# Clearing the expert output rows during the input projection, with K and V stored three tiles later

**Trace summary.** One profiled execution on the slowest core, in us unless ns is written; L12 is line 12 of the kernel. 1 busy time (PEld: TensorE's weight loads), 2 busy tenths in 40 slices (PEclk: granted clock), 3 DMA queues, 4 the chain that ended last, 5 costly groups with the idle time before them and its releaser, 6 DMA issues.

```text
span 1083.1 us, 19546 instructions
## 1 busy us (share of the span) xinstructions
PE 1051.1 (97%) x8052; PEld 684.3 (63%) x8052; DVE 448.0 (41%) x1100; ACT 272.8 (25%) x594; POOL 130.3 (12%) x167
## 2 busy tenths in 40 slices
PE   7999999999999999999999999999999999997987
PEld 6899999999967767888744433444434444443323
DVE  5414546233167657888864421212211111111156
ACT  7212221110137863323121111111111111111114
POOL 1001211002100000000112111121111112021010
PEclk9999999999999999999999999999999999999999
DMA  8216776234144206113999999999999999999987
GB/s 256 79 39 159 167 189 162 70 119 137 60 137 156 83 28 275 40 78 126 397 369 410 407 419 420 420 418 422 419 418 420 418 419 418 419 418 419 422 341 310
DMA packets 111133, 294.73 MB, mean 272 GB/s; under 512 B 43874, under 2 KB 68602, under 8 KB 86146
## 3 DMA queue, kind: packets, MB, share of 16 engines
q1 hardware_dynamic: 61634, 245.00, 56.9%
q0 software_dynamic: 14960, 40.03, 10.7%
q10 hardware_dynamic: 34448, 8.42, 3.5%
HBM read 276.38 MB, written 32.07 MB: 285 GB/s over the span
## 4 chain that ended last, share of the span: by engine, by line
PE 81%; DMA 7%; SPq 7%; DVE 3%; issue 1%; ACT 1%; DVEq 0%; POOLq 0%; ACTq 0%
PE psum L1292 15%; PE psum L916 9%; PE psum L918 8%; PE psum L917 8%; PE psum L1350 7%; SPq L782 6%; PE psum L1306 5%; PE psum L1050 3%; DMA expert_w<-in_w_up 3%; PE psum L1052 3%; PE psum L1051 3%; PE psum L1333 2%; PE psum L1276 2%; DMA y_tile<-y_rows 2%; PE psum L1001 1%
## 5 line engine op out<-in xcount | busy, mean ns | idle before, releaser
L1292 PE MATMUL psum<-expert_w,xT 128*64 128x512 f32 x512 | 228.9, 600 | 8.3 <-DMA expert_w<-in_w_up 8.1
L1294 PE MATMUL psum<-expert_w,xT 128*64 128x512 f32 x512 | 229.0, 600 | 0.0
L916 PE MATMUL psum<-h_hi,w_hi 128*128 128x344 f32 (+2 forms) x576 | 185.8, 323 | 3.0 <-DVE h_lo L1826 3.0
L918 PE MATMUL psum<-h_hi,w_lo 128*128 128x344 f32 (+2 forms) x576 | 184.0, 319 | 0.0
L917 PE MATMUL psum<-h_lo,w_hi 128*128 128x344 f32 (+2 forms) x576 | 183.9, 319 | 0.0
L1292 PEld LDWEIGHTS psum<-expert_w,xT 128*64 128x64 f32 x512 | 69.1, 138 | 145.6 <-issue 143.1
L1350 PE MATMUL psum<-expert_w,hT 128*64 128x512 f32 x512 | 116.9, 598 | 0.9 <-DVE hT L2425 0.9
L916 PEld LDWEIGHTS psum<-h_hi,w_hi 128*128 128x128 f32 x576 | 108.2, 188 | 5.4 <-DVE h_lo L1826 3.9
L917 PEld LDWEIGHTS psum<-h_lo,w_hi 128*128 128x128 f32 x576 | 108.3, 188 | 0.0
L918 PEld LDWEIGHTS psum<-h_hi,w_lo 128*128 128x128 f32 x576 | 108.2, 188 | 0.0
L2413 DVE TENSOR_TENSOR hid<-psum,silu_gate 64x512 f32<-64x512 f32 x32 | 21.8, 683 | 197.5 <-ACT silu_gate L1665 187.1
(11 more groups left out here) (335 smaller groups left out, 1383.2 us busy)
## 6 DMA issues: line engine op xcount, KB each, us to landing
expert_w<-in_w_gate SPq DMA_DIRECT2D x64, 1024.0 KB, 24.9
expert_w<-in_w_up SPq DMA_DIRECT2D x64, 1024.0 KB, 28.2
expert_w<-in_w_down SPq DMA_DIRECT2D x64, 1024.0 KB, 28.2
w_raw<-in_w_in SPq DMA_DIRECT2D x24, 512.0 KB, 5.3
y_tile<-y_rows SPq DMA_DIRECT2D x16, 512.0 KB, 13.0
kv<-in_cache_k POOLq DMA_DIRECT2D x24, 256.0 KB, 5.1
kv<-in_cache_v POOLq DMA_DIRECT2D x24, 256.0 KB, 4.7
x_tile<-in_x_prompt SPq DMA_DIRECT2D x8, 512.0 KB, 5.4
```

The source lines that it names most:

```text
L916: mm(ps, wh[:, k, :], h_hi[:, k, cols], start=(k == 0), stop=False)
L918: ins = mm(ps, wl[:, k, :], h_hi[:, k, cols], start=False, stop=(k == KD - 1))
L1292: mm(bank(0)[0:HEAD, :], xT[:, k, 0:HEAD], up[:, k, :], start=(k == 0), stop=(k == KD - 1), skip_group_check=True)
L1294: ins = mm(bank(0)[HEAD:P, :], xT[:, k, 0:HEAD], gate[:, k, :], start=(k == 0), stop=(k == KD - 1), skip_group_check=True)
```

**Starting point.**

| | before |
|---|---|
| median of 3 executions | 1087.75 us (1085.33 to 1090.65) |
| profiled execution, its own time | 1085.33 us |
| its span in the profile | 1083.1 us |
| TensorE busy | 1051.1 us (97%) |
| VectorE / ScalarE / GpSimd busy | 448.0 / 272.8 / 130.3 us |
| DMA, mean | 272 GB/s |
| chain that ended last | PE 81%, DMA 7%, SyncE's queue 7%, DVE 3% |

**Reference program.**

```python
def _mix_in(h, w_in):
    proj = h @ w_in                    # 1024 -> q, k, v, b, c, hv of 512 columns each
    q, k, v, b, c, hv = jnp.split(proj, [...], axis=-1)
    return q.reshape(shp), k.reshape(shp), v.reshape(shp), b, c * hv

qp, kp, vp, bp, up = _mix_in(_rmsnorm(hp, norm_mix), w_in)
attn_p = _combine([_branch_prompt(qp, kp, vp, d) for d in (1, 4, 16)])
attn_s = _combine([_branch_sample(qs, kk, vv, d, w_buf) for d in (1, 4, 16)])   # over cache_k, cache_v
conv_p, st_p = _short_conv(up, zeros, conv_w)
hp = hp + _mix_out(attn_p, bp * conv_p, ...)
f = _moe(tok, ...)                     # top-1 of 4 groups, top-2 of 8 experts in it
y_prompt = _rmsnorm(hp + f, norm_final)
# outputs: y_prompt, y_sample, k_prompt = kp, v_prompt = vp, and the sample and conv states
```

**Modification.** SyncE issues the nine clearing DMAs right after the load of projection weight tile 14 (`TURN_AT + 1`, the tile b0), and no longer behind the loads of `w_out`. ScalarE issues the stores of K tile i at the end of projection tile v_i, three tiles later than before, and those of V tile m at the end of projection tile 12 + m (c0, u0, b0, c1), also three tiles later. The counts of `blocks_turned` that ScalarE waits for name the same transposed tiles as before. Everything else is left as it was.

```diff
--- before.py
+++ after.py
@@ -546,6 +546,7 @@
         SCORE_AT = 5
         TURN_AT = SCORE_AT + NS
         MASK_AT = TURN_AT + 3
+        CLEAR_AT = TURN_AT + 1
         VALUES_AT = len(tiles) - 6
 
         def values_after(t):
@@ -722,6 +723,9 @@
             sp.dma_start(a["conv_sample_old"], a["state_conv"][:, 1, :]).then_inc(out_misc, 16)
             for t in range(3, len(tiles)):
                 load_win(t)
+                if t == CLEAR_AT:
+                    for c in range(NT):
+                        sp.dma_start(y_d[P * c:P * c + rows(c), :], a["zeros"][0:rows(c), :]).then_inc(y_cleared, 16)
                 if t == MASK_AT:
                     sp.wait_ge(scored, NS + 1)
                     sp.wait_ge(sample_turned, 1)
@@ -755,8 +759,6 @@
                 if k >= 4:
                     sp.wait_ge(wo_ready, k - 3)
                 sp.dma_start(wo_raw[k % 4], a["w_out"][k * P:(k + 1) * P, :]).then_inc(wo_in[k % 4], 16)
-            for c in range(NT):
-                sp.dma_start(y_d[P * c:P * c + rows(c), :], a["zeros"][0:rows(c), :]).then_inc(y_cleared, 16)
             sp.wait_ge(pv_done, LAST_FAR)
             sp.dma_start(gffn, a["norm_ffn"].partition_broadcast(P)).then_inc(router_in, 16)
             sp.dma_start(wr, a["w_router"]).then_inc(router_in, 16)
@@ -1519,11 +1521,11 @@
                     ins.then_inc(act_emptied, 1)
                 if n < 2 or (kind, i) not in tiles:
                     continue
-                m = tiles.index((kind, i)) - MA - 1
+                if kind == "v":
+                    store_turned(k_turned, "k_prompt", i, i + 1, kn_out)
+                m = tiles.index((kind, i)) - 3 * MA
                 if 0 <= m < MA:
-                    store_turned(k_turned, "k_prompt", m, m + 1, kn_out)
-                elif MA <= m < 2 * MA:
-                    store_turned(v_turned, "v_prompt", m - MA, m + 1, v_out)
+                    store_turned(v_turned, "v_prompt", m, MA + m + 1, v_out)
                 if tiles.index((kind, i)) == VALUES_AT + NS // 2 - 1:
                     act.wait_ge(spv_ready, 1)
                     nc.scalar.copy(kv[:, 0, 0:NS * P], bank(4, 2)).then_inc(sample_copied, 1)
```

**Outcome.** Slower: a run takes 0.98% more time than it did.

| | before | after |
|---|---|---|
| median | 1087.72 us (6 executions) | 1099.03 us (6 executions, 1095.92 to 1100.84) |
| ratio after / before | | 1.0098, 95% interval 1.0075 to 1.012 |
| profiled execution, its own time / span | 1085.33 / 1083.1 us | 1099.81 / 1097.6 us |
| TensorE busy | 1051.1 us (97%) | 1055.8 us (96%) |
| chain that ended last | PE 81%, DMA 7%, SPq 7% | PE 78%, SPq 11%, DMA 3%, ScalarE's queue 2% |

The changed kernel is 11.3 us (1.0%) slower. The profiled execution of before was 2.4 us faster than its median and that of after 0.8 us slower than its own, so the two spans differ by 14.5 us, and 3.2 us of that comes from which executions were profiled and isn't counted as an effect of the change.

What follows compares the result with a forecast made beforehand. TensorE was taken to set the pace where the change acts. The sum was 1087.75 - 0 (at most 0.63, TensorE's idle time in the projection stretch) + 0, or about 1087.5 us, range 1083.0 to 1092.0.

Steps and rivals of the forecast that it cites:

- the clearing was free in its old place: Attention stretch, 340 to 370 us: TensorE busy 30.00 of 30.00 us, DMA at 0.46, so removing the clearing gains 0.
- the stores may move three tiles later at no cost: Projection: last K store near 167 us, first cT write at 191.8 us, some 20 us slack; V stores end near 215 us.
- the last K and V issues: Projection stores after the move: last K issue near 167 us, V stores ending near 215 us instead of 177.6 us.
- the clearing is about 16.4 us of transfers, near 146 us: Projection: nine issues over 5.2 us landing within 11.2 us, about 16.4 us near 146 us instead of 344 us.
- the weight tiles behind it are loaded early enough: Projection: a weight tile behind the clearing is asked for three tiles, about 37 us, ahead and absorbs 16.4 us.
- The step that failed: Clearing in its new projection place, near 146 us: no work added to TensorE, no order on it changed, plus 0.
- The way to the slower side that the prediction held strongest: Near 146 us: cache_k load 16.4 us late, VectorE hangs, TensorE lacks banks, once or twice 4 us; with late cT, 1095 us.
- A chance of 0.10 for a slower kernel: Whole kernel: chance 0.10 of slower by over 0.5%, against 0.81 within 0.5% and 0.09 faster by over 0.5%.

**Why the prediction was wrong.**

The main cause of the 11.3 us (1087.72 before, 1099.03 us after): ScalarE issues the K and V stores itself, and issued one while the clearing that SyncE had issued filled the DMA engines. One issue didn't return for 14.4 us (18.3 us for the four of one tile, where the four issued at that time took 3.5 us before). ScalarE also empties the PSUM banks and splits the weights, so TensorE ran on for 11 us on the banks that were free, waited 9.4 us (0.6 before), and then lost 2.4 us at the 1.2 GHz level of its clock. Two runs show it: with the stores left in their new places and the clearing put back the kernel took 1086.60 us, and with the clearing moved but no store issued while it was under way 1087.79 us.

The forecast was 1087.5 us, from 1083.0 to 1092.0; 1099.03 us was measured. Point by point:

- That the clearing was free in its old place, and that taking it away there gains nothing, held: TensorE was busy 30.00 of 30.00 us from 340 to 370 us with it and without it. ScalarE issued no DMA there (its last store had gone out at 177.6 us), so the same 4 MB held nobody.
- That the stores may move three tiles later at no cost held: with the stores alone moved the kernel took 1086.60 us, ratio 0.9995 (0.9984 to 1.0007). The first write of cT stood at 191.9 us there (191.8 before). The prediction had the last K and V issues at about 167 and 215 us, and they were at 164.9 and 210.8 us: it took 12.4 us for a tile, from the first issue of the first K store to the last issue of the fourth, which has three further issues in it, while the stores of successive tiles stand 11.3 to 12.3 us apart. Nothing hung on that.
- That the clearing is about 16.4 us of transfers, near 146 us, and that the weight tiles behind it are loaded early enough, held: it was issued from 147.3 to 152.8 us with at most 15.0 us to landing, and with no store issued into it the kernel took 1087.79 us, though a weight load then took up to 15.0 us to land (9.2 before).
- The step that failed: the clearing in its new place was put at plus 0, because "Nothing is added to TensorE's work and no order on it changes". The runs show plus 11 us in its place, as a wait for ScalarE and the slow clock behind it. The prediction counted the moved transfers as bytes with slack and looked for who waits for their data. It didn't ask which engines issue DMAs in that time, and what else these engines have to do. The row for it was there: in the kernel before, the longest issue of a store had already taken 2.3 us where the shortest took 0.3, so the length of an issue wasn't fixed.
- The way to the slower side that the prediction held strongest named the right place (stores, cache loads and the clearing meet near 146 us), that TensorE would run out of free banks, and nearly the right price (1095 us), but another victim: a cache load that comes 16.4 us late for VectorE. With the clearing moved and no store in its way the slowest cache_k load took 5.7 us longer than before (12.8 instead of 7.1 us), and nothing was lost. That the price came near is luck. A chance of 0.10 for a slower kernel was too low: the DMA share was 0.65 in the new place before the clearing came there, and only 0.17 in the old place once it had left (0.46 with it), so it went to where the queues were busier.

What fixes the size: a store is held for about as long as clearing remains in front of it. The long issue ended at 166.9 us, and the clearing had landed by 167.8 us. With four of the nine clearing DMAs moved it ended at 161.6 us, and they had landed by 161.8 us. Of such a hold TensorE forgives 9 us. With all nine moved ScalarE was held for 18.3 us and TensorE waited 9.4 us; with the stores in their old places 19.3 and 10.3 us; with four moved 10.9 and 1.9 us. The difference is 9 us each time. It is less than the 11 us from ScalarE's stop to TensorE's, because ScalarE, when it comes back, splits a weight tile first and empties banks after that: from the end of the hold to TensorE's next matmul 2.5 us pass, in the run with four moved as with nine. With four moved the kernel took 1087.35 us (ratio 1.0004, 0.9988 to 1.002).

The Trainium skill, page "DMA: Bandwidth & Descriptors", section "Issuing engines are not separate DMA queues", says that DMAs of different issuing engines run on the same 16 DMA engines and interleave; the trace agrees that they share them: from 145 to 175 us the packets of SyncE's queue took 48.2% of the 16 engines' time, those of GpSimd's 23.4% and those of ScalarE's 20.2%. It adds that the time to initiate a DMA "is usually small relative to the DMA itself". Here it was not: one issue of a 128 KB K store took 14.4 us, where these stores took 3.9 us at the median from issue to landing, and the measurement decides.

Its section "Queues, rings and completion order" says that each DMA engine takes turns between queues packet by packet. From that one could expect smaller clearing packets to shorten the hold of a store. With the clearing in 1 KB pieces the four issues took 19.3 instead of 18.3 us, the next store was held too, and the kernel took 1109.11 us: that expectation doesn't hold here. Where in the path the issue is held stays open, and so does whether other traffic of 4 MB than these copies from DRAM to DRAM would hold it as well: no run tried another.

The clock is no cause of its own: it fell to 0.50 while TensorE stood, and came back after it ran again. The Trainium skill, page "TensorE: Matmul & The Clock Gate", Part 1, has the same two levels for an idle and a busy array; the trace agrees, with 0.29 us between matmuls at the lower level and 0.16 at the upper.

**What to carry to other kernels.**

When transfers are moved, list the engines that issue DMAs while they are under way, and what each of these has to do next: a store issued by the engine that empties PSUM can stop that engine until bulk traffic in front of it has landed. Price it by how long the engine can be held before TensorE waits (9 us here), not by the bytes. If the place is wanted all the same, move the clearing in portions that fit into that slack, or keep that engine's issues out of its way: both gave the time of before back (1087.35 us with less than half of the clearing moved, 1087.79 us with no store issued into it), and neither was faster than it.

**What the runs showed of the hardware.**

- One issue of a 128 KB store, in 128-byte pieces, on ScalarE's queue took from 0.3 to 2.3 us in the kernel before and up to 14.4 us (15.3 us with the clearing alone moved) behind 4 MB of clearing issued by SyncE; up to 9.1 us behind 2 MB. The engine did nothing else in that time.
- SyncE's issues of the same clearing took 0.5 to 0.7 us each in the old place and 0.6 to 1.3 us among the other traffic of the new one, in large pieces. In 1 KB pieces they took 0.7 to 10.5 us.
- With the DMA engines at a share of 1.00 and 339 GB/s from 150 to 170 us, the slowest weight load took 15.0 us to land instead of 9.2 and the slowest cache_k load 12.8 instead of 7.1. TensorE waited for neither.
- Once the clearing had landed, at a share of 1.00 and 213 GB/s from 170 to 190 us, eight issues of K stores took 7.9 us: a full share alone didn't hold them.
